# Norm scales applied to the products, a delta-rule prompt chain that starts from the meta state, and an earlier HGRN2 front in a two-layer hybrid trunk

**Trace summary.** The page is one execution under the profiler, slowest core; times in us unless marked ns, Lnnn a source line. Parts: engine busy times, 40 slices in busy tenths (PEclk is TensorE's granted clock), DMA queues, the critical chain, the costliest instruction groups (busy, mean ns, idle before and its releaser), DMA issues.

```text
span 1964.5 us, 33346 instructions
## 1 busy us (share of the span) xinstructions
PE 1763.5 (90%) x13834; PEld 1657.1 (84%) x13834; DVE 920.0 (47%) x1471; ACT 613.3 (31%) x980; POOL 289.8 (15%) x339
## 2 busy tenths in 40 slices
PE   3989877797798999999998999777879999999996
PEld 3989745796688999999998998556668999999996
DVE  4489967642245434343434111268743634444342
ACT  3234544221233212121223232466532322222121
POOL 0136300241010000000020000267702000000001
PEclk9999979796799999999999999867769999999998
DMA  6122310000021222222221222201112222222221
GB/s 173 56 63 65 120 33 7 38 2 1 33 92 58 82 78 82 77 83 78 82 77 62 86 75 75 66 34 59 47 55 86 64 77 82 78 81 79 79 81 49
DMA packets 37166, 132.41 MB, mean 67 GB/s; under 512 B 4816, under 2 KB 7712, under 8 KB 36560
## 3 DMA queue, kind: packets, MB, share of 16 engines
q1 hardware_dynamic: 35552, 122.11, 19.9%
q0 software_dynamic: 1088, 6.25, 0.9%
q10 hardware_dynamic: 432, 2.73, 0.5%
HBM read 119.90 MB, written 10.84 MB: 67 GB/s over the span
## 4 chain that ended last, share of the span: by engine, by line
PE 73%; DVE 15%; ACT 5%; issue 3%; POOL 1%; DMA 1%; DVEq 0%; SPq 0%; ACTq 0%; POOLq 0%
PE ps L371 57%; PE ps L1515 3%; DVE arena L1114 1%; DVE arena L595 1%; DVE best L1116 1%; PE ps L786 1%; DVE xn L322 1%; PE ps L807 1%; DVE x_lo L339 1%; DMA h<-in_x 1%; PE ps L805 1%; DVE wsp L357 1%; PE ps L904 1%; ACT rn L301 1%; DVE arena L1780 1%
## 5 line engine op out<-in xcount | busy, mean ns | idle before, releaser
L371 PE MATMUL ps<-x_hi,wsp 128*128 128x296 f32 x4096 | 745.8, 303 | 29.9 <-DVE x_lo L339 27.3
L371 PEld LDWEIGHTS ps<-x_hi,wsp 128*128 128x128 f32 x4096 | 622.2, 191 | 38.9 <-issue 21.3
L353 ACT ACTIVATE wsp<-ring 128x1024 fp32r<-128x1024 f32 x200 | 211.9, 1061 | 906.8 <-PE ps L371 877.6
L371 PE MATMUL ps<-x_lo,wsp 128*128 128x296 f32 x2048 | 449.3, 301 | 0.0
L371 PE MATMUL ps<-hid,wsp 128*128 128x296 f32 x3072 | 421.1, 299 | 0.0
L371 PEld LDWEIGHTS ps<-hid,wsp 128*128 128x128 f32 x3072 | 420.3, 189 | 0.0
L357 DVE TENSOR_TENSOR wsp<-ring,wsp 128x1024 fp32r<-128x1024 f32 x200 | 249.2, 1247 | 217.1 <-ACT wsp L353 216.5
L371 PEld LDWEIGHTS ps<-x_lo,wsp 128*128 128x128 f32 x2048 | 337.9, 191 | 0.0
L425 DVE TENSOR_TENSOR h<-h,ps 128x592 f32<-128x592 f32 x80 | 61.8, 772 | 327.6 <-PE ps L371 327.6
L470 DVE TENSOR_SCALAR sq<-ps 128x592 f32<-128x592 f32 x64 | 49.6, 775 | 204.5 <-PE ps L371 204.5
L287 POOL TENSOR_TENSOR rn<-sq 128x592 f32<-128x592 f32 x4 | 7.6, 1909 | 857.6 <-ACT sq L278 857.6
(11 more groups left out here) (318 smaller groups left out, 1896.5 us busy)
## 6 DMA issues: line engine op xcount, KB each, us to landing
ring<-in_w SPq DMA_DIRECT2D x200, 512.0 KB, 3.6
arena<-in_shgrn SPq DMA_DIRECT2D x8, 512.0 KB, 3.6
out_hgrn_s<-arena SPq DMA_DIRECT2D x8, 512.0 KB, 2.9
arena<-in_kvpages SPq DMA_DIRECT2D x16, 192.0 KB, 2.4
h<-in_x SPq DMA_DIRECT2D x4, 592.0 KB, 17.8
out_y<-xn SPq DMA_DIRECT2D x1, 2368.0 KB, 7.0
arena<-in_sdelta POOLq DMA_DIRECT2D x1, 2048.0 KB, 8.4
out_delta_s<-arena POOLq DMA_DIRECT2D x1, 2048.0 KB, 7.2
```

The lines of the kernel that those rows point to most:

```text
L353: nc.scalar.activation(wsp[:, j % 2, 0, :], ring[:, j % SLOTS, :], ACT.Copy).then_inc(w_hi, 1)
L371: mm = nc.tensor.matmul(ps[:, 2 * (j % 2) + e, 0:HALF], a[:, k * P:(k + 1) * P], b[:, k, e * HALF:(e + 1) * HALF], start=(k == 0 and a is ...
```

**Old kernel.**

- three runs: 1964.08, 1964.26, 1965.65 us
- profiled execution, its span: 1966.28 us, 1964.5 us
- mean granted clock of TensorE: 0.924
- busy: TensorE, DVE, ACT, POOL: 1763.5, 920.0, 613.3, 289.8 us
- data from and to memory: 119.90 and 10.84 MB

**Reference program.**

```python
def _rmsnorm(x, g, eps=1e-6):
    y = xf * lax.rsqrt(jnp.mean(xf * xf, axis=-1, keepdims=True) + eps)
    return (y * g.astype(jnp.float32)).astype(x.dtype)

def _gated_delta_chunks(...):          # a step of the scan, per chunk
    v_new = u - jnp.einsum('bhtd,bhde->bhte', w, S)
    o = jnp.einsum('bhtd,bhde->bhte', qq * jnp.exp(gam)[..., None], S) + jnp.einsum('bhts,bhse->bhte', attn, v_new)
    S = S * jnp.exp(gl)[..., None] + jnp.einsum('bhsd,bhse->bhde', kk * jnp.exp(gl - gam)[..., None], v_new)

def _hgrn2_chunks(...):                # a step of the scan, per chunk
    attn = jnp.sum(qq[..., :, None, :] * dec * kk[..., None, :, :], axis=-1)
    o = jnp.einsum('bhtd,bhde->bhte', qq * jnp.exp(cb), S) + jnp.einsum('bhts,bhse->bhte', attn, vv)
    S = S * jnp.exp(cl[..., 0, :])[..., None] + jnp.einsum('bhsd,bhse->bhde', kk * jnp.exp(cl - cb), vv)

def _sq_relu_mlp(x, w_up, w_down):
    return jnp.square(jax.nn.relu(x @ w_up)) @ w_down
```

**Change tried.**

**Norm scale on the products.** A norm multiplies each token (column) by one number, so it can be applied behind the matmul. Now the raw tile times the norm's gain is split as soon as its residual lands (`act_h_hi`, `dve_h_lo`); `x_free` says that the unit before has read a tile's old split. The next stage's first unit starts on it, and `pe_norm` stands behind that unit. In the FFN nothing is scaled until the down units' residual, which is multiplied by `rt` (one over the mean square, since the hidden values are squared) and then added (`dve_ffn_residual`). In the odd projection DVE multiplies each product with `rt` as it evacuates it, and ACT applies silu apart from that; in the values stage the copy on ACT carries a per-token scale `rcol`, for which norm 2 has one-column matmuls for five token tiles. At the start three units (U_RAW) run on raw x; from unit 3 on the split is of the normalized x as before, and the small projection stands behind unit 2 instead of unit 1. Its DMAs change order: x tiles and weights take turns on SP, ACT issues `vecs` first and the constants behind the second tile.

**Delta-rule chain from the meta state.** Tile 0 updates the prompt's state from its 16 meta rows alone. The masked products of the 8 sample sequences (512 columns, two per head) stand between the products of steps 1 to 4 on TensorE, and the output of a tile in the step behind it. Half-banks of two heads take the state chain.

**HGRN2.** All 16 sigmoids and head 0's first three decays run in the values stage, POOL's clears are spread, and the next head's front moves: on DVE from levels 1, 4 and 5 to 0, 2 and 3, on ACT from level 3 (behind the decay) to level 1 (ahead of it). Buffers are laid out anew for this.

```diff
+            if n == 2:
+                for t in range(NT):
+                    c = slice(COL0[t], COL0[t] + ROWS[t])
+                    for last, v in enumerate((rn[:, :], sq[:, 1, :])):
+                        mm = nc.tensor.matmul(ps[0:ROWS[t], 6, HALF + t:HALF + t + 1], v[:, c], C("ones")[:, 0:1],
+                                              start=(not last), stop=bool(last), skip_group_check=True)
...
+        def act_h_hi(n, k):
+
+            if n == 0:
+                nc.scalar.wait_ge(sg(f"x_in{k * XIN // KT}"), 16)
+            else:
+                if n % 2 and k < KT - 1:
+                    nc.scalar.wait_ge(sg("x_free"), (KT - 1) * (n // 2) + k + 1)
+                act_h_ready(n, k)
+            nc.scalar.activation(x_hi[:, k, :], h[:, k, :], ACT.Copy, scale=ln_scale(n, k)).then_inc(sg("x_hi"), 1)
+
+        def dve_h_lo(n, k):
+            split_count[0] += 1
+            nc.vector.wait_ge(sg("x_hi"), split_count[0])
+            nc.vector.scalar_tensor_tensor(out=x_lo[:, k, :], in0=h[:, k, :], scalar=ln_scale(n, k),
+                                           in1=x_hi[:, k, :].bitcast(F32), op0=ALU.mult, op1=ALU.subtract)\
+                .then_inc(sg("x_split"), 1)
...
                                               start=(k == 0 and a is wh and b is x[0]),
                                               stop=(k == KT - 1 and a is wl))
+                if free and k < KT - 1:
...
+        def dve_odd(u0):
+            nc.vector.wait_ge(sg("norm_rt"), 3)
+
+            def step(i):
+                for j in range(GROUP):
+                    nc.vector.wait_ge(w_used, u0 + GROUP * i + j + 1)
+                    nc.vector.tensor_tensor(pairs(proj[:, GROUP * i + j, :]), ps[:, 2 * (j % 2):2 * (j % 2) + 2, 0:HALF],
+                                            pairs(rt), ALU.mult).then_inc(bank_free, 1)
+                    dve_w_lo(u0, GROUP, i, j + 2)
+            with nc.vector.Fori(0, 3) as i:
+                step(i)
...
+            for k in range(KT - 1):
+                act_h_hi(norm, k)
+            act_w_hi(u0, GROUP, 0, GROUP + 1)
+            act_h_hi(norm, KT - 1)
+            act_square(norm, KT - 1)
...
+        def dve_ffn_residual(n, base, i, j, k):
+
+            nc.vector.wait_ge(w_used, base + STEP * i + j + 1)
+            nc.vector.tensor_tensor(pairs(scaled[:, j % 2, :]), ps[:, 2 * (j % 2):2 * (j % 2) + 2, 0:HALF],
+                                    pairs(rt), ALU.mult).then_inc(bank_free, 1)
+            nc.vector.wait_ge(bank_free, base - VUNITS * n + STEP * i + j + 3)
+            nc.vector.tensor_tensor(h[:, k, :], h[:, k, :], scaled[:, j % 2, :], ALU.add).then_inc(sg("h_new"), 1)
...
             for j in range(GROUP):
+                if j == GROUP - 1:
+                    for k in range(KT - 1):
+                        dve_h_lo(norm, k)
                 dve_residual(u0, GROUP, 0, j, j)
+                if j == GROUP - 1:
+                    dve_h_lo(norm, j)
...
+            def step(i):
                 for j in range(GROUP):
-                    pe_unit(u0, STEP, i, j, X_SPLIT, x_tiles(3 * n + 2) if j == 0 else None)
+                    pe_unit(u0, STEP, i, j, X_SPLIT, x_tiles(3 * n + 3) if j == 0 and isinstance(i, int) else None)
...
+                    for g in range(2):
+                        nc.tensor.wait_ge(sg("sc_s"), 2 * (t - 1) + g + 1)
+                        for hd in TWO[g]:
+                            mm = nc.tensor.matmul(half_bank(g, R)[:, hd % 2], kT(hd, t), sp_st[:, t % 2, hd, :],
+                                                  start=False, stop=True, skip_group_check=True)
+                        mm.then_inc(sg("sc_r"), 1)
+                    pe_scan_out(t - 1)
+                    pe_sample_kv(2 * (t - 1))
+                for g in range(2):
+                    nc.tensor.wait_ge(sg("sc_rb"), 2 * t + g + 1)
+                    for hd in TWO[g]:
+                        mm = nc.tensor.matmul(half_bank(2 + g, R)[:, hd % 2], Tt[t][0:R, hd, 0:R], rbuf[0:R, hd, :],
+                                              start=True, stop=True)
+                    mm.then_inc(sg("sc_v"), 1)
...
+                    pe_sample_kv(2 * (t - 1) + 1)
+                for g in range(2):
+                    nc.tensor.wait_ge(sg("sc_vn"), 2 * t + g + 1)
+                    r = slice(0, R) if t else slice(SAMP, HEAD)
+                    for hd in TWO[g]:
+                        mm = nc.tensor.matmul(half_bank(4 + g)[:, hd % 2], kd[t][r, hd, :], vn[r, hd, :],
                                               start=True, stop=True)
                     mm.then_inc(sg("sc_kv"), 1)
...
+            R = ROWS[t]
+            vn = vnew if t else vnew0
+            if t:
+                nc.tensor.wait_ge(sg("sc_ob"), t)
+            for hd in range(DNH):
+                o = bank(6, P, R)[:, hd]
+                if t:
+                    nc.tensor.matmul(o, sp_st[:, t % 2, hd, :], qT(hd, t), start=True, stop=False)
+                mm = nc.tensor.matmul(o, vn[0:R, hd, :], at_s[t][0:R, hd, 0:R], start=(t == 0), stop=True)
+            mm.then_inc(sg("sc_o"), 1)
...
+        def pe_sample_kv(n):
+
+            hd, a = n // 2, 4 * (n % 2)
+            nc.tensor.wait_ge(sg("sc_vm"), hd + 1)
+            if n:
+                nc.tensor.wait_ge(sg("sc_kv0"), n)
+            nc.tensor.matmul(ps[:, 7, :], kd[0][0:HEAD, hd, :],
+                             vmask[hd % 2][0:HEAD, a:a + 4, :].rearrange("p s c -> p (s c)"),
+                             start=True, stop=True).then_inc(sg("sc_kvm"), 1)
 
...
             for u in range(U_EVEN):
-                pe_unit(Units.even, U_EVEN, 0, u, X_SPLIT, x_tiles(0) if u == 0 else None)
-                if u == 1:
+                pe_unit(Units.even, U_EVEN, 0, u, X_SPLIT, x_tiles(u // U_RAW) if u in (0, U_RAW) else None)
+                if u == 0:
+                    nc.tensor.wait_ge(const_in, 16)
+                    pe_norm(0)
+                if u == U_RAW - 1:
...
+        def dve_even_raw(u):
+
+            if u == 0:
+                nc.vector.wait_ge(sg("norm_rt"), 1)
+            nc.vector.wait_ge(w_used, u + 1)
+            nc.vector.tensor_tensor(pairs(proj[:, EVEN_TILES[u], :]), ps[:, 2 * (u % 2):2 * (u % 2) + 2, 0:HALF],
+                                    pairs(rn[:, :]), ALU.mult).then_inc(bank_free, 1)
+            if u == 0:
+                dve_norm(0, xn0)
+            if u == U_RAW - 1:
+                for k in range(KT):
+                    dve_x_lo(xn0, k)
+
...
-                if j < EARLY:
-                    act_sigmoids(j)
-
+                if j < 4:
+                    act_sigmoids(2 * j)
+                    act_sigmoids(2 * j + 1)
                 if j == 4:
...
+                if j == 5:
                     act_decay(0, -1)
+                if j == 6:
                     act_decay(0, 0)
+                    act_decay(0, 1)
...
                         nc.scalar.activation(v5[0:ROWS[t], t, 512 * a:512 * (a + 1)], ps[0:ROWS[t], v_bank(a, t), :],
-                                             ACT.Copy).then_inc(sg("v_out"), 1)
+                                             ACT.Copy, scale=rcol[0:ROWS[t], t:t + 1]).then_inc(sg("v_out"), 1)
...
-                    if hd < HGH and l < HLEVELS - 1:
+                    if l == 1 and hd + 1 < HGH:
+                        act_front_ln(hd + 1)
+                    if hd < HGH and l < HLEVELS - 1 and (hd or l):
                         act_decay(hd, l + 1)
                     if hd + 1 < HGH and l >= HLEVELS - 1:
                         act_decay(hd + 1, l - HLEVELS)
...
-                    if l == 3 and hd + 1 < HGH:
-                        act_front_ln(hd + 1)
                     if l == 5 and hd < HGH:
...
             dve_level(0, 0)
+            dve_level(0, 1)
             nc.vector.wait_ge(sg("v_out"), 2 * NT)
...
-                    if l == 1 and hd + 1 < HGH:
+                    if l == 0 and hd + 1 < HGH:
                         dve_front_f(hd + 1)
-                    if l == 4 and hd + 1 < HGH:
+                    if l == 2 and hd + 1 < HGH:
                         dve_front_scan(hd + 1)
-                    if l == 5 and hd + 1 < HGH:
+                    if l == 3 and hd + 1 < HGH:
                         dve_front_lk(hd + 1)
...
                 c = slice(KT // XIN * i, KT // XIN * (i + 1))
                 sp.dma_start(h[:, c, :], x[:, c, :]).then_inc(sg(f"x_in{i}"), 16)
-            for s in range(SLOTS):
+                if i < 2:
+                    sp.dma_start(ring[:, i, :], w[i]).then_inc(w_in[i], 16)
+            for s in range(2, SLOTS):
                 sp.dma_start(ring[:, s, :], w[s]).then_inc(w_in[s], 16)
...
-            act.dma_start(cst[:, :], consts).then_inc(const_in, 16)
-            act.dma_start(vec[:, :], vecs).then_inc(const_in, 16)
-            act.dma_start(wsm, wsmall).then_inc(small_in, 16)
-            act.wait_ge(const_in, 32)
+            act.dma_start(vec[:, :], vecs).then_inc(sg("vec_in"), 16)
```

(7 more changed lines are left out.)

424 lines of the change are left out of this document (226 added, 198 removed).

**Estimate beforehand.** TensorE, busy 90% of the span, was taken as the bound, with gaps elsewhere. Savings 22.7 - 0.8 + 0.9 + 10.7 + 24.6 + 11.3 = 69.4 from 1966.3 gave 1896.9, less 2.0 for the median: 1895 us, range 1872 to 1918.

**Outcome.** Run time went down by 2.5%.

The changed kernel took 1916.81 us (median of four runs, 1910.28 to 1918.86) beside 1964.83 us (four runs, 1964.08 to 1965.65) for the kernel before: a ratio of 0.9754, 95% interval 0.9742 to 0.9766. It is faster by 48.0 us; 69.4 were forecast. Its profiled execution took 1918.86 us, span 1917.0, so the two spans differ by 47.5.

A forecast was written before the change was run, and what follows sets the result against it.

The forecast's parts named there:

- two rivals that did not come: Scan's clock staying at 1.2 GHz (1919 us, chance 0.08) and norms saving nothing (1918 us, chance 0.04).
- The rival in which the norms save nothing: Norms: unit 0 waits for the last split, or unit 1 for ones products' operands, as before; 1918 us, chance 0.04.
- the 9 of the prediction's sign: Norms: the next stage's unit 0 should be released about 9 us after the last residual, three times.
- its 8.98: Norms: predicted stretch of one unit, 6.56 us, plus two ones products, 2.42, in place of 17.55 us.
- the slower rival: FFN: down units become DVE-bound at 7.7 us, each 1.1 longer, 70 us over 64 units; 1966 and more, chance 0.03.
- what follows hangs on C, when the constants have landed: Start: constants landed at C = 24 us (20 to 27), unit 3 ending at C + 42.2; 10.7 us saved.
- the new piece: Start, behind unit 2: eight low parts, a weight split, an evacuation and three of five small products; 16.5 us in all.
- The rival with the clock at 1.2 GHz: Scan: TensorE waits for half-bank copies, its clock stays down and nothing is saved; 1919 us, chance 0.08.
- I take 20.6 a period: HGRN2: POOL's 4.94 us wait goes, new stalls total 3.7; period 20.6 for 20.81 us over five steady ones.
- The rival with a period of 18 us: HGRN2: POOL's wait was the true bound, no new stall counts, period falls to 18 us; 1882 us, chance 0.15.
- One of its own signs of being wrong: FFN: the prediction is wrong if the FFN's windows are longer than 415 us for the same units.
- the likeliest case: Whole kernel: the forecast of 1895 us, spanning 1884 to 1906 by the bounds of start and HGRN2; chance 0.70.

The follow-up runs named there:

- the square of four runs: Changed kernel with HGRN2's front early or late, ACT's decays in place or two levels ahead: early/in place 1916.5, late/in place 1911.7, early/ahead 1906.8, late/ahead 1912.0 us.

**Why the prediction was right and where it was off.**

The direction, the range and the order of the terms held; the size was 21 us too large. That 1916.81 lies inside the range is partly luck: it is 1.2 us from the upper end, which was set there for two rivals that did not come, and the scan's 6.4 us above its term made up for half of the 12.1 that were in no term. By its own steps:

- **Norms.** Right in mechanism and size: 9.0, 5.4 and 9.1 against 8.57, 5.6 and 8.57. Putting the ones products ahead of the unit gave back 5.2 of the 9.1 us in one stage, so more than half of the gain is that unit 0 need not wait for them; what the moved scaling and split give, no run takes apart. The rival in which the norms save nothing is out. Unit 0 was released 4.4 us behind the last residual (573.40 to 577.77) and not the 9 of the prediction's sign, since the ones products come after it; from the end of the unit before to the start of unit 1 it is 8.2 us (571.17 to 579.34), to set beside its 8.98. The added residual instruction is hidden in 64 units (FFN 0: 6.56 us each), and shows only at the tail, 0.8, as forecast; the slower rival needed 7.7 us on DVE for a down unit, and DVE's busy time in FFN 0 is 197.41 of 406.70 us.
- **Start.** The mis-sized term: 10.7 forecast, 2.9 measured. The step that failed is "what follows hangs on C, when the constants have landed" with C = 24. The constants landed sooner, at 21.4, but the ones products ran at 30.75, behind unit 0, and unit 0 waited for the last x tiles, a wait that is in no term. These landed at 25.9, 2.4 us later than before (the prediction read 22.28 as their landing before; it was 23.5); two weight units now stand ahead of them, which no run took away. The history's pieces held the loads back in both kernels (107 to 169 GB/s from 11 to 20 us before, 132 to 278 from 12 to 25 after), and issuing them later gave 8.5 us. Behind unit 2 the new piece was sized 16.5 us between the units; it was 19.7 (67.33 less 47.59), because the small products waited 5.3 us for copies behind the low parts and then ran at the lower clock; low parts between the copies gave 8.3 us. So of the 8.1 us by which unit 3 came late (74.27 for 66.2), 6.75 are the later ones products and 3.2 that piece; ones products and unit 1 gave 2.6 back (9.3 for 11.9), and the rest lies in units 2 and 3.
- **Scan.** 31.0 against 24.6. The rival with the clock at 1.2 GHz did not come. The forecast let the clock come back 12 us behind step 1's start; TensorE's dense work begins with tile 0, at about 464, and by the first solve, at 474.12, eight products took 1.06 us again. So the first step took 7.65 us (state product to state product, 470.77 to 478.42) where 12.6 were counted, and the others took 8.13 where 8.27 were, with TensorE as the bound. The Trainium skill ("TensorE: Matmul & The Clock Gate", What's actually happening) has activity as what lifts the throttle. The trace agrees: TensorE works from 464 on with few gaps at a clock of 0.50, and the clock is 0.97 to 1.00 from 472 on.
- **Attention and preparation**, which the change does not touch, gave back 2.2 us in these two profiles. That is no more than what executions differ by: from the end of unit 23 to the scan's first product the changed kernel and its edits, none of which touches this stretch, took 215.7 to 220.6 us, and the kernel before 217.9. The difference shows in the clock. These are 12 us of the preparation in the kernel after, then in the kernel before.

```profile
337.00:349.00 12.00, 11.44 (x69) 11.36 (x70) 4.73 (x16) 2.94 (x12) 1.59 (x2) 0.59 0.47 176
```

```profile
340.00:352.00 12.00, 11.18 (x95) 11.11 (x95) 5.45 (x18) 4.17 (x14) 1.59 (x2) 0.86 0.48 176
```

Busy for the same time, at a granted clock of 0.59 instead of 0.86, TensorE got 69 matmul records done instead of 95. What sets it in one execution and not in the next stays open.
- **HGRN2.** 12.2 forecast with the odd stage's 0.9, 5.5 measured. The first multiply came as forecast, about 10 us sooner: from the end of unit 119 to the first head's end it takes 76.5 us instead of 86.2. But each period got longer, by 0.4 to 2.1 us, where 0.2 less was taken; the seven lost 6.6, and 2.4 came back behind the last head. The step "I take 20.6 a period" failed in its list of new waits: it had the logarithms and the near blocks ahead of the decays, and missed that decay 2 already stood behind an output copy that waits for TensorE. The contention of which the prediction warned is there in part (L1899 takes 2.14 to 2.25 us for three of the eight heads and 0.77 to 0.92 for the others; L1738, the same work while POOL waited, 0.77 for all in the kernel before), but the square of four runs shows that the order on ACT decides the sign. The rival with a period of 18 us fell with the term: POOL's wait was not the bound. Nor was it 4.94 us in every period, as that rival had it, but 3.5 to 4.9. The six full periods average 20.9 us in the kernel before, 21.7 in the changed one and 20.8 with the decays ahead, where POOL waits 3.4 to 6.1 us for TensorE; what holds the period there no run shows.
- **FFN 1.** 12.1 us lost, in no term and no rival. The changed kernel writes out the FFN's first step ahead of the loop, which moved the loop; FFN 1's then refetched its instructions at each pass. The prediction asked of the order only what moved, not where a loop lies. One of its own signs of being wrong came true here: FFN 1's 62 units behind the first two took 418.8 us instead of 406.7. The Trainium skill ("Runtime: NRT & Kernel Launch", Instruction fetch mechanics) says that a taken branch whose target isn't in the current window of two pages forces a fetch before execution goes on. The trace agrees with the fetch (pieces of 16 KB, bunched at the loop's head) and with the stall (2.08 and 1.72 us of idle TensorE). It does not agree with two pages: FFN 0's loop, about six pieces long, fetched nothing between 771.9 us and its end at 993.0, over two taken branches. The same section of the Trainium skill gives TensorE 128 KiB of instruction memory. By size both loops fit into that, so size alone does not tell why FFN 1's refetched. Without this loss the gain would have been 59.6 us in the profiled spans, near the edge of the likeliest case.
- **Sums.** Three of the prediction's sums do not follow from their parts. 12 us at the lower clock are 0.78 of a step of 15.4, so step 1 would come to 13.8 and not 12.6. Four steps of 15.4 and an output of 3.4 are 65.0 and not 65.7. And the bounds of start and HGRN2, added, give 1878 to 1904 and not 1884 to 1906. None changes the outcome.

**What to carry to other kernels.**

Where a scale can wait behind a matmul, start the stage without it: the gain is the whole chain of the norm less what must stand between two units, and it can be read beforehand to half a microsecond. A move that takes away one engine's wait is worth what the next in-order queue allows, so look at what each instruction is queued behind, and try the move and the queue's order as a square of four. After any edit that writes code out, compare the units of a loop pass by pass: a loop can cost more only for lying elsewhere.

**What the runs showed that was not expected.**

A loop of 16 units, about six fetches of 16 KB long (one every 17 us of its 105), ran its later passes without a fetch in FFN 0, and with fetches throughout in FFN 1; moved by one more step written out, it ran without again (101 fetches to 89, 13 us). 144 KB in small pieces held back a start with some 9 MB to load: the rate beside them fell to 132 to 278 GB/s from about 400, and loading them behind x brought the last tile 8.5 us sooner. The same kernel took 215.7 to 220.6 us for one stage that no edit touched, so a step of two microseconds between two profiles has to be set beside more profiles before it is given a cause.
